# Hybrid decoder step: first weights on ScalarE's queue, samples' values on column quarters, a narrower mask and one product per head for the samples' denominators

## The edit

Four things. (1) Slot 0 of layer 0 is fetched on ScalarE's queue behind constants and vectors, not on SyncE's behind x, and three loads of GpSimd (small matrices, GLA state, mLSTM maxima) are issued after the squares of the first norm are added up. (2) The third tile of the values (32 tokens) is no longer 8 products of 512 columns but 32 products of 128 columns, four per weight row, each in its own quarter of the array's columns; ScalarE then copies it in four pieces. (3) The mask of mLSTM is put on 128 and 160 columns, not on 416, and two products with the bias row become one. (4) The samples' sum over n is one product of 32 columns per head, with the ones as weights and q times n (made by VectorE) as the moving side, where it was eight of 4 columns per head.

```diff
-        l_nbc, w0 = carve(w0, 2, NB, 64)
+        l_nq, w0 = carve(w0, 2, NS)
...
                     for s in range(N_IN):
-                        slot(s)
+                        if s or layer:
+                            slot(s)
...
                 dma(pool, "load_shift", r_hs[:, :, :], dram(0, "shift"))
-                dma(pool, "load_mat", mat[:, :], dram(0, "mat"))
-                dma(pool, "load_gla", g_s0[:, :, :], dram(0, "gla"))
-                dma(pool, "load_m0", l_m0[0:4, :], dram(0, "ml_m"))
...
                     fold("pre_mix")
+                    if layer == 0:
+                        dma(pool, "load_mat", mat[:, :], dram(0, "mat"))
+                        dma(pool, "load_gla", g_s0[:, :, :], dram(0, "gla"))
+                        dma(pool, "load_m0", l_m0[0:4, :], dram(0, "ml_m"))
...
-                    for g, t in tiles_of("in_tok"):
+                    for g, t in tiles_of("in_tok")[:2]:
                         c0, n = TT[t[1]]
                         gemm(g, None, lhs=lambda k: H[:, k, c0:c0 + n])
+
+                    g, t = tiles_of("in_tok")[2]
+                    bank_free(g)
+                    for k in range(KD):
+                        slot_here(t[2] + 4 * k)
+                        for j in range(4):
+                            last = mm(ps[NS * j:NS * j + NS, BANK[g], 0:P], H[:, k, TP:N], block_of(t[2] + 4 * k + j),
+                                      start=k == 0, stop=k == KD - 1)
+                    last.then_inc(S("gemm_done"), 1)
...
-                        put(bias[:, 0:416], ident, C("bias_m", 416))
+
+                        put(bias[:, 0:128], ident, C("bias_m", 416)[:, 0:128])
+                        add(bias[:, 256:416], ident, C("bias_m", 416)[:, 256:416])
                         add(bias[:, 0:256], sel, l_nm[0:4, 0:TP])
-                        add(bias[:, 256:384], sel, l_nm[0:4, P:TP])
-                        add(bias[:, 384:416], sel, l_nm[0:4, TP:N])
+                        add(bias[:, 256:416], sel, l_nm[0:4, P:N])
...
-                        for den, h, r, hp, out in sums:
-                            st = l_nbc[r, hp, b, :] if den else l_c0[r, hp, b * 64:(b + 1) * 64]
-                            last = add(out[:, TP + b * TS:TP + (b + 1) * TS], st, l_qw[r, hp, b * TS:(b + 1) * TS])
+                        for den, h, r, hp, out in sums[:4]:
+                            add(out[:, TP + b * TS:TP + (b + 1) * TS], l_c0[r, hp, b * 64:(b + 1) * 64],
+                                l_qw[r, hp, b * TS:(b + 1) * TS])
+                    for den, h, r, hp, out in sums[4:]:
+                        last = add(out[:, TP:N], C("ones", 64, 64, r.start), l_nq[r, hp, :])
...
                 act.dma_start(vec[:, :, :], t_in["vec"].rearrange("l p n -> p l n")).then_inc(S("load_first"), 16)
+
+                act.dma_start(ring[:, 0, :], t_in["w"][0, 0, :, :]).then_inc(S("slot_full0"), 16)
...
-                        n = TT[t[1]][1]
-                        copy(VT[0:n, t[1], :], ps[0:n, BANK[g], :], "bank_read_act")
+                        if t[1] < 2:
+                            copy(VT[:, t[1], :], ps[:, BANK[g], :], "bank_read_act")
+                        else:
+                            for j in range(4):
+                                copy(VT[0:NS, 2, j * P:(j + 1) * P], ps[NS * j:NS * j + NS, BANK[g], 0:P],
+                                     "bank_read_act" if j == 3 else None)
...
-                    copy(l_nbc, l_n0.rearrange("p a (b o) -> p a b o", o=1).broadcast_to([P, 2, NB, 64]))
+                    tt(l_nq.rearrange("p a (b t) -> p a b t", b=NB), l_qw.rearrange("p a (b t) -> p a b t", b=NB),
+                       l_n0.rearrange("p a (b o) -> p a b o", o=1).broadcast_to([P, 2, NB, TS]), MUL)
```

## What the kernel has to compute

```
h = rms_norm(x, norm_pre_mix)
proj = h @ w_in                     # columns for the four branches and their gates
v_gla, v_mlstm = ...                # 256 + 256 columns of proj, the "values"
# mLSTM, chunked, per head:
w_intra = exp(d - m_t) * (q @ k^T)  # d masked causally with -inf
num = w_inter * (q @ C) + w_intra @ v
den = w_inter * (q @ n) + sum(w_intra)
out = num / max(|den|, exp(-m_t))
x = x + rms_norm(mixed, norm_post_mix)   # then cross-attention, then ConvFFN
```

## Where the time went without the edit

| | us |
|---|---|
| median of 3 runs | 1913.11 (1911.31 to 1916.32) |
| the profiled execution | 1909.92, span 1908.0 |
| TensorE busy | 1811.6 (95%) |
| VectorE busy | 575.1 (30%) |
| ScalarE busy | 449.3 (24%) |
| mean granted clock of TensorE | 0.978 of full speed |

### Its profile

The page is one execution under the profiler, slowest core; times in us unless marked ns, Lnnn a source line. Parts: engine busy times, 40 slices in busy tenths (PEclk is TensorE's granted clock), DMA queues, the critical chain, the costliest instruction groups (busy, mean ns, idle before and its releaser), DMA issues.

```text
span 1908.0 us, 27719 instructions
## 1 busy us (share of the span) xinstructions
PE 1811.6 (95%) x11116; PEld 1335.7 (70%) x11116; DVE 575.1 (30%) x1316; ACT 449.3 (24%) x969; POOL 112.7 (6%) x190
## 2 busy tenths in 40 slices
PE   6999899999999899999999999999999998999997
PEld 5576567767766677777766765677676676777775
DVE  1331247341203344330034212563221231533301
ACT  2233224122122331111032332331311322311100
POOL 1002100010001010000010030000100110100000
PEclk9999979999999999999999998999999999999999
DMA  8513312146335534333174133121543373333431
GB/s 301 175 57 79 126 64 96 63 145 246 133 143 208 207 126 142 133 133 126 55 252 155 39 84 144 57 89 58 228 153 119 132 297 148 110 134 139 147 113 47
DMA packets 67058, 257.84 MB, mean 135 GB/s; under 512 B 8561, under 2 KB 36658, under 8 KB 39666
## 3 DMA queue, kind: packets, MB, share of 16 engines
q1 hardware_dynamic: 55154, 201.62, 29.9%
q0 software_dynamic: 11360, 54.21, 7.7%
q10 hardware_dynamic: 416, 0.25, 0.0%
HBM read 246.85 MB, written 9.19 MB: 134 GB/s over the span
## 4 chain that ended last, share of the span: by engine, by line
PE 88%; DVE 4%; ACT 3%; issue 3%; DMA 1%; SPq 0%; POOL 0%; ACTq 0%; DVEq 0%; POOLq 0%
PE banks L787 39%; PE banks L816 15%; PE banks L738 7%; PE banks L771 6%; PE banks L794 5%; PE banks L735 4%; PE banks L845 3%; PE banks L743 3%; PE banks L1035 1%; PE banks L1004 1%; DVE o_branches L1883 1%; PE banks L1423 1%; PE banks L1442 1%; DMA weight_ring<-in_w 1%; ACT work L1505 1%
## 5 line engine op out<-in xcount | busy, mean ns | idle before, releaser
L787 PE MATMUL banks<-h_normed,weight_ring 128*128 128x288 f32 x1888 | 459.4, 406 | 1.1 <-ACT h_normed L1505 1.1
L787 PEld LDWEIGHTS banks<-h_normed,weight_ring 128*128 128x128 f32 x1888 | 358.6, 190 | 100.4 <-ACT h_normed L1505 1.5
L816 PE MATMUL banks<-h_normed,weight_ring 128*128 128x288 f32 x1024 | 286.5, 424 | 9.4 <-ACT values_by_token L1673 9.3
L816 PEld LDWEIGHTS banks<-h_normed,weight_ring 128*128 128x128 f32 x1024 | 192.4, 195 | 71.7 <-ACT values_by_token L1673 12.7
L787 PE MATMUL banks<-work,weight_ring 128*128 128x288 f32 (+1 forms) x960 | 226.8, 399 | 1.8 <-issue 1.8
L787 PEld LDWEIGHTS banks<-work,weight_ring 128*128 128x128 f32 x960 | 182.2, 190 | 46.1 <-issue 2.6
L1505 ACT ACTIVATE work<-banks 128x512 f32<-128x512 f32 (+8 forms) x204 | 93.9, 460 | 293.2 <-PE banks L743 79.0
L771 PE MATMUL banks<-h_normed,weight_ring 128*128 128x288 f32 x480 | 123.8, 409 | 0.0
L1883 DVE TENSOR_TENSOR squares<-squares 128x288 f32<-128x288 f32 (+2 forms) x40 | 20.3, 508 | 329.4 <-ACT squares L1543 329.2
L771 PEld LDWEIGHTS banks<-h_normed,weight_ring 128*128 128x128 f32 x480 | 88.5, 190 | 30.9 <-issue 9.2
L845 PE MATMUL banks<-h_normed,weight_ring 128*128 128x288 f32 x288 | 79.8, 436 | 25.0 <-DMA weight_ring<-in_w 18.5
(11 more groups left out here) (301 smaller groups left out, 1747.2 us busy)
## 6 DMA issues: line engine op xcount, KB each, us to landing
weight_ring<-in_w SPq DMA_DIRECT2D x172, 1024.0 KB, 4.8
work<-in_mem_k POOLq DMA_DIRECT2D x12, 1024.0 KB, 11.1
work<-in_mem_v POOLq DMA_DIRECT2D x12, 1024.0 KB, 9.7
work<-in_pool SPq DMA_DIRECT2D x128, 80.0 KB, 2.0
weight_ring<-in_pool SPq DMA_DIRECT2D x64, 80.0 KB, 2.0
projected<-in_mem_k POOLq DMA_DIRECT2D x4, 1024.0 KB, 22.5
projected<-in_mem_v POOLq DMA_DIRECT2D x4, 1024.0 KB, 6.9
weight_ring<-in_pool POOLq DMA_DIRECT2D x32, 80.0 KB, 2.3
```

The lines of the kernel that those rows point to most:

```text
L787: last = mm(ps[:, bank, 0:width], block_of(first + k), rhs(k), start=k == 0, stop=k == n - 1)
L816: last = mm(ps[:, BANK[g], 0:N], block_of(t[2] + k), H[:, k, :] if t[0] == "gate" else O[:, 2 * n + k, :], start=k == 0, stop=k == t[3] - 1)
```

## Expected

TensorE, busy for 95% of the span, was taken to bound the kernel. Start 4.5, samples' tile 7.5, mask 1.2 and denominators 3.8 sum to 17.0 us: 1913.1 - 17.0 = 1896.1 us, range 1890 to 1903.

## Measured

The kernel now needs 1.4% less time.

The changed kernel takes 1889.47 us (median of 4 runs, 1888.34 to 1895.56) against 1914.71 us for the kernel before beside it: a ratio of 0.9864, 95% interval 0.9836 to 0.9891. The forecast was 1896.1 us with a range of 1890 to 1903. Six more executions on another occasion gave 1888.97 us against 1916.94, a ratio of 0.9856 (0.9819 to 0.9894).

What follows compares the result with a forecast made beforehand.

Steps and rivals of the forecast that it cites:

- the step that put the clock at nothing: Whole span: the forecast sum of 17.0 us had four terms and none for a changed clock.
- The tile: Values of the samples: 64 overlapping quarter instructions a layer take about 2.8 us, not 7.05; saves 7.5 us in all.
- the mask: mLSTM mask: 128 of 416 columns less, but TensorE then waits for ScalarE and VectorE anyway; saves 1.2 us.
- The start: Kernel start: slot 0 lands near 10 us, the last gained block limits at about 15.5; first two tiles end 4.5 us earlier.
- the feared slower case: Samples' tile: quarters don't overlap, each instruction exposes its weight load at 0.2 us; costs 12.5 us, total 1916; slower 0.01.
- The denominators: Samples' sums in mLSTM: four groups a layer lose half their small instructions; saves 3.8 us in both layers.

## Review

### Why the prediction was right in direction and too small

The change was forecast to bring 17.0 us, and the time 1896.1 us with a range of 1890 to 1903. Measured were 1889.47 us, 25.2 less than the kernel before beside it. The main cause of the outcome is what the forecast named, work taken from an engine that is busy for 95% of the span: at an equal granted clock of TensorE the whole change is worth 20.4 us (±1.1), and the samples' tile is the largest part of it. With the tile's 32 products put into one quarter of the array's columns, the kernel took 1903.63 us and lost 10.8 us of those 20.4. (Equal clock means a fit over 98 executions of seven kernels, in which a span grows by 1.57 us for each 0.001 that the mean granted clock is lower.) What failed is the step that put the clock at nothing: it was 0.0050 higher than before, worth another 7.9 us. The tile and the mask were also sized too small, by 1.5 and 1.7 us.

- **The start: right in size, wrong in one step.** It was said that the first weights (slot 0) land near 10 us, that the first two tiles are then limited by ScalarE's last input block at about 15.5 us, and that they end 4.5 us earlier. The weights landed between 8.95 and 10.35 us in four profiles with the new start, and TensorE's first product began 0.13 to 0.14 us behind them, between 9.09 and 10.48 us, where it had been 14.38 to 14.97. The sum of the first norm's squares, behind those tiles, came at 21.3 us on average against 25.6 in the three profiles with the old start: 4.3 us. But ScalarE's blocks limited nothing. In the first profile the last one was ready at 14.28 us, and TensorE, once started, waited for none. What held it was its own pace, as its first 9 to 12 instructions began 0.48 us apart (7 to 11 of them with the old start) and all later ones 0.24. So that 4.3 us came out so close to 4.5 is in part luck. With GpSimd's loads put back at the start, the first product began at 12.18 us and the sum came at 22.5: of the 4.3 us, 3.1 are the place of slot 0 in a queue and 1.2 are the three loads. At an equal clock that kernel was 3.1 us (±1.7, from only four executions) slower than the whole change, of which its start explains 1.2.
- **The tile: right in mechanism, 1.5 us too small.** It was said that four quarters overlap, as they do elsewhere in this kernel, and that 64 instructions take 2.2 to 3.8 us a layer, since none can be below 0.034 us. They took 1.96 us, 0.031 each. The bound came from the shortest products of another form and was no bound. The longer wait for ScalarE's four copies was sized about right: 0.61 us a layer for 0.5. In all 4.49 us a layer in the trace, 9.0 us where 7.5 were forecast. In one quarter the same instructions took 7.17 us, so four quarters are 3.7 times as fast. The Trainium skill, on the page "TensorE: Matmul & The Clock Gate", Part 3, says that products with different tile positions in the array run at the same time, and gives 2.38 times for three tiles of 32 output rows. The trace agrees that they run at the same time; its 3.7 is for four tiles, and no run here has three. The same run answers the feared slower case, each new instruction exposing its weight load at 0.2 us: even without any overlap each took 0.112 us (7.17 / 64), and the tile would have cost what it cost before.
- **The mask: too small.** It was put at 1.2 us, because TensorE then waits for ScalarE and VectorE anyway. That step failed. TensorE's wait for VectorE behind the heads is 2.22 us in the profiles before and after, so the chain of the heads moves forward with TensorE's products and almost nothing is hidden: only in two of ten stages with the narrower mask did TensorE wait elsewhere for VectorE, 0.53 and 0.85 us before the third head. The trace shows 0.29 us a head, 2.3 us in all, at the higher clock and twice that at the lower; the mask alone is worth 2.9 us (±1.0) at an equal clock.
- **The denominators: right in their work, 3.8 us forecast.** At the higher clock the sums take 6.01 us where they took 7.62, so 3.2 us in both layers, and the part alone is worth 3.7 us (±1.0) at an equal clock.
- **The clock: put at nothing.** The sum took it for granted that TensorE's mean granted clock stays as it is. One kernel differs from execution to execution: the kernel before was seen at 1908.57 us with a mean granted clock of 0.980 and at 1932.12 with 0.964. The changed kernel's mean clock is 0.9783 (±0.0019) against 0.9733 (±0.0012), worth 7.9 us. By the 20.4 us at an equal clock alone the first executions would have come to 1894.3 us (1914.71 - 20.4), inside the range; the 4.8 us below that are put down to the clock, though the clocks of the kernel before were not recorded beside those executions. With the denominators' change alone, the mean clock was 0.0026 (±0.0019) above the kernel before, worth 4.1 us; with the start and the tile alone it was 0.9722, no higher than before. So the denominators bring about as much again through the clock as the 3.7 us of their work. The other half of the 0.0050 is traced to no part. The Trainium skill, on the page "TensorE: Matmul & The Clock Gate", Part 1, gives two levels, 1.2 and 2.4 GHz, and says that the same kernel has different numbers of products at the lower level at its start. The traces agree: the granted clock in them is 1.00 or 0.50 of full speed, instructions of 288 columns begin 0.24 or 0.48 us apart, and 9 and 11 of the first ones have the slower pace in the two profiles of the changed kernel.

Open stays how the new denominators raise the mean clock. The stretch behind the sums was at the lower clock in two of six stages with the old denominators and in none of ten with the new ones, which is too few to tell, and TensorE's fewer products and VectorE's shorter work ahead of them were not taken apart.

### What to carry to other kernels

Where a product has only 32 output rows, give four of them a quarter of the array's columns each: here the same 64 instructions took 1.96 us in place of 7.17, at the price of 0.6 us for reading the result in four pieces. At a kernel's start, don't queue the first weights behind other loads (3.1 us here), and keep what the first product doesn't need out of the transfers until they have landed (1.2 us here). When a kernel runs at a clock that varies, write down each execution's clock and compare at an equal one: the narrower mask looked like nothing when timed alone (0.9999), and was worth 2.9 us.

### What the runs showed of the hardware that was not expected

- A span grew by 1.57 us for each 0.001 of granted clock lost, where it would be 1.9 us if all of the span followed the clock (0.001 of 1908 us): about four fifths of what a lower clock could cost is paid here.
- Fewer products of four columns (384 instructions in place of 512), in a stage that was itself at the higher clock in most traces, went together with a mean granted clock that was 0.0041 higher over 98 executions; the cause is open.
- Instructions of 128 columns in four quarters follow each other every 0.031 us, faster than the 0.034 us of the smallest 64x64 products with four columns.
- The first 7 to 12 instructions of TensorE begin 0.48 us apart and the following ones of the same shape 0.24, in all eight profiles, so a product at the start of this kernel costs twice what it costs later.
